# Band attention of a hybrid encoder, from one head at a time to head pairs on the halves of the array

### What does this kernel compute?

```python
logits = jnp.einsum("bnqhd,bnkhd->bnhqk", qc, kb).astype(jnp.float32) * (HEAD_DIM_A ** -0.5) + bias
logits = jnp.where(valid[None, :, None, None, :], logits, NEG_INF)
p = jax.nn.softmax(logits, axis=-1).astype(v.dtype)
o = jnp.einsum("bnhqk,bnkhd->bnqhd", p, vb)
...
logits = jnp.einsum("bqhd,bkhd->bhqk", q, kk).astype(jnp.float32) * (HEAD_DIM_A ** -0.5) + bias
p = jax.nn.softmax(logits, axis=-1).astype(v.dtype)
return jnp.einsum("bhqk,bkhd->bqhd", p, vv).reshape(B, L, WIDTH_A)
```

### What does the change do?

Items of a head pair.

An item is now `(p, t)`: 4 pairs by 5 tiles, 20 items in place of 40.

- `scores` issues two matmuls for a prompt tile, one on each half of the array's rows, into banks 2 and 3. For the decode rows it uses a block-diagonal query tile `qbd` (both heads, 128 x 128, filled by `decode_queries` on DVE and zeroed by POOL), so that one set of three matmuls serves both heads.
- `scale_probs` on DVE divides the probabilities by their sums before they are turned. `head_normalise` is gone.
- `probs` turns both heads' probabilities into banks 4 and 5, and ACT alone copies them out, both heads in one instruction. `probs_out` on DVE is gone.
- `values` has V as the stationary operand (64 columns, one half of the array's columns for each head) and the turned probabilities as the moving one. Its result has features on the partitions, so `pair_out` is gone; `attn_out` reads the result of `values`.
- The order on PE in a step: `scores(k)`, the half unit, `cache_keys` in every fifth step, `probs(k - 1)`, `values(k - 2)`. `AT_A` has 18 steps out of 22, all but those with t = 3. PE waits for the token copies of the keys (`tok_evac`) before the first step and no longer inside `cache_keys`.
- The bias strips of a pair are loaded together; a small table (`spread`) is loaded once per layer and not once.

The result that is computed is the same. Of `scores`, `probs` and `values` only the new lines are shown, since the old ones stand above.

```diff
-        AT_A = [2] + [k for k in range(1, NA + 1) if k % TT in (0, TT - 1)] + [NA + 2]
+        AT_A = [k for k in range(STEPS_A) if k % TT != QT - 1]
...
-        ITEMS_A = [(h, t) for h in range(HA) for t in range(TT)]
+        PAIRS = HA // 2
+        ITEMS_A = [(p, t) for p in range(PAIRS) for t in range(TT)]
         ITEMS_R = [(h, t) for h in range(HR) for t in range(TT)]
         NA, NR = len(ITEMS_A), len(ITEMS_R)
-        STEPS_A = NA + 4
+        STEPS_A = NA + 2
...
                 def attn_out(p):
-                    eng.wait_ge(ot_ps, HA // 2 * l + p + 1)
+                    eng.wait_ge(pv_done, NA * l + TT * (p + 1))
                     nc.scalar.activation(q_rev[:, p, 0:SEQ].rearrange("p (t q) -> p t q", t=QT),
-                                         backwards(ps[:, 7, :].rearrange("p (t q) -> p t q", t=QT), P), ACT.Copy)
-                    nc.scalar.activation(q_rev[:, p, SEQ:TOK], backwards(ps[:, 2, 0:DEC], DEC), ACT.Copy).then_inc(ot_out, 1)
+                                         backwards(ps[:, 6, :].rearrange("p (t q) -> p t q", t=QT), P), ACT.Copy)
+                    nc.scalar.activation(q_rev[:, p, SEQ:TOK], backwards(ps[:, 7, 0:DEC], DEC), ACT.Copy).then_inc(ot_out, 1)
...
+                        w = P * (t + 1)
+                        nc.scalar.activation(pt[:, k % 2, :, 0:w], ps[:, 4:6, 0:w], ACT.Copy).then_inc(pt_out, 1)
...
+                    if t < QT:
+                        for hh in range(2):
+                            e = sc[:, k % 2, hh, 0:P * (t + 1)]
+                            last = nc.scalar.activation(e, e, ACT.Exp, scale=-1.0, bias=least[:, k % 2, hh:hh + 1],
+                                                        accum_out=sums[:, k % 2, hh:hh + 1])
+                    else:
+                        e = sc_dec[:, k % 2, 0:TOK]
+                        last = nc.scalar.activation(e, e, ACT.Exp, scale=-1.0, bias=least[:, k % 2, 0:1],
+                                                    accum_out=sums[:, k % 2, 0:1])
+                    last.then_inc(exped, 1)
...
                 for k in range(STEPS_A):
-                    if k < NA and head_before(k - 1) in range(1, HA, 2):
-                        attn_out(head_before(k - 1) // 2)
-                    if k % (2 * TT) == 1 and k < NA:
-                        cache_keys(k // (2 * TT))
-                    if 0 <= k - 2 < NA and by_act(k - 2):
-                        probs_out(k - 2)
+                    if k >= TT + 2 and (k - 2) % TT == 0:
+                        attn_out((k - 2) // TT - 1)
                     if k < NA:
                         exponentials(k)
+                    if k % TT == 3 and k < NA:
+                        cache_keys(k // TT)
+                    if 1 <= k <= NA:
+                        probs_out(k - 1)
                     if k in AT_A:
                         half_unit(PRE + AT_A.index(k))
...
+                    strip = strips[p % 2]
+                    for hh in range(2):
+                        if t < QT:
+                            r, w = slice(0, P), P * (t + 1)
+                            src, bias, dst = ps[:, 2 + hh, 0:w], strip[:, hh, STRIP - w:STRIP], sc[:, k % 2, hh, 0:w]
+                            c = hh
+                        else:
+                            r = head_rows(hh)
+                            src, bias = ps[r, 2:4, 0:HALF], halves(strip[P - DEC:P, hh, 0:TOK])
+                            dst = halves(sc_dec[r, k % 2, 0:TOK])
+                            c = 0
+                        last = nc.vector.tensor_tensor_reduce(out=dst, in0=src, in1=bias, scale=1.0, scalar=3e38, op0=ALU.add,
+                                                              op1=ALU.min, accum_out=least[r, k % 2, c:c + 1])
+                    last.then_inc(biased, 1)
+                def scale_probs(k):
+                    p, t = ITEMS_A[k]
+                    n = 2 if t < QT else 1
+                    dve.wait_ge(exped, NA * l + k + 1)
+                    nc.vector.reciprocal(rsum[:, k % 2, 0:n], sums[:, k % 2, 0:n]).then_inc(sums_inv, 1)
+                    dve.wait_ge(sums_inv, NA * l + k + 1)
+                    for hh in range(n):
+                        e = sc[:, k % 2, hh, 0:P * (t + 1)] if t < QT else sc_dec[:, k % 2, 0:TOK]
+                        last = nc.vector.tensor_scalar(e, e, rsum[:, k % 2, hh:hh + 1], None, ALU.mult)
+                    last.then_inc(p_scaled, 1)
...
+                for k in range(STEPS_A + 1):
                     if k < NA:
                         add_bias(k)
-                    if 0 <= k - 2 < NA and not by_act(k - 2):
-                        probs_out(k - 2)
-                    if k in AT_A:
-                        half_unit(PRE + AT_A.index(k))
+                    if k - 1 in AT_A:
+                        half_unit(PRE + AT_A.index(k - 1))
+                    if k % TT == 1 and k < NA:
+                        decode_queries(k // TT)
+                    if k < NA:
+                        scale_probs(k)
...
                 def scores(k):
+                    p, t = ITEMS_A[k]
+                    keys = qk[:, 4 + p, :]
+                    waits = [(biased, NA * l + k)] if k else []
                     if t < QT:
                         for semaphore, count in waits:
                             pe.wait_ge(semaphore, count)
+                        for hh in range(2):
+                            hr = head_rows(hh)
+                            last = nc.tensor.matmul(ps[:, 2 + hh, 0:P * (t + 1)], q_rev[hr, p, tok(t)], keys[hr, 0:P * (t + 1)],
+                                                    start=True, stop=True)
                     else:
+                        waits.append((kct_evac, PAIRS * l + p + 1))
+                        waits.append((qbd_ready, PAIRS * l + p + 1))
                         wait_apart(pe, *waits)
+                        q = qbd[:, p % 2, :]
+                        nc.tensor.matmul(ps[:, 2, 0:HALF], q, kc_t[:, 0:HALF], start=True, stop=True)
+                        nc.tensor.matmul(ps[:, 3, 0:SEQ - HALF], q, kc_t[:, HALF:SEQ], start=True, stop=True)
+                        last = nc.tensor.matmul(ps[:, 3, SEQ - HALF:HALF], q, keys[:, SEQ:TOK], start=True, stop=True)
+                    last.then_inc(s_ps, 1)
...
                 def probs(k):
+                    p, t = ITEMS_A[k]
+                    waits = [(p_scaled, NA * l + k + 1)]
+                    if k:
+                        waits.append((pt_out, NA * l + k))
                     wait_apart(pe, *waits)
+                    if t < QT:
+                        for hh in range(2):
+                            for s in range(t + 1):
+                                last = nc.tensor.transpose(ps[:, 4 + hh, P * s:P * s + P], sc[:, k % 2, hh, P * s:P * s + P], ident)
+                    else:
+                        for s in range(QT):
+                            nc.tensor.transpose(ps[:, 4, P * s:P * s + P], sc_dec[:, k % 2, P * s:P * s + P], ident)
+                        last = nc.tensor.transpose(ps[0:DEC, 5, 0:P], sc_dec[:, k % 2, SEQ:TOK], ident)
+                    last.then_inc(pt_ps, 1)
+                def values(k):
+                    p, t = ITEMS_A[k]
+                    waits = [(pt_out, NA * l + k + 1)]
+                    if t == 0 and p:
+                        waits.append((ot_out, PAIRS * l + p))
+                    if t == QT:
+                        waits.append((vc_loaded[p % RING], 16 * (PAIRS // RING) * l + 16 * (p // RING + 1)))
+                    wait_apart(pe, *waits)
                     if t < QT:
                         for s in range(t + 1):
+                            for hh in range(2):
+                                last = nc.tensor.matmul(ps[head_rows(hh), 6, tok(t)], va[:, s, DA * (2 * p + hh):DA * (2 * p + hh) + DA],
+                                                        pt[:, k % 2, hh, P * s:P * s + P], start=s == 0, stop=s == t)
                     else:
                         for s in range(QT):
+                            for hh in range(2):
+                                nc.tensor.matmul(ps[head_rows(hh), 7, 0:DEC], vc_tok[:, p % RING, s, DA * hh:DA * hh + DA],
+                                                 pt[:, k % 2, 0, P * s + DA * hh:P * s + DA * hh + DA], start=s == 0, stop=False)
+                        for hh in range(2):
+                            last = nc.tensor.matmul(ps[head_rows(hh), 7, 0:DEC], va[0:DEC, QT, DA * (2 * p + hh):DA * (2 * p + hh) + DA],
+                                                    pt[0:DEC, k % 2, 1, DA * hh:DA * hh + DA], start=False, stop=True)
                     last.then_inc(pv_done, 1)
...
-                def pair_out(p):
-                    pe.wait_ge(o_normed, HA * l + 2 * p + 2)
-                    pe.wait_ge(biased, NA * l + min(2 * TT * (p + 1) + QT - 1, NA))
-                    for t in range(TT):
-                        r = rows(t)
```

(79 more changed lines are left out.)

182 lines of the change are left out of this document (58 added, 124 removed).

### What did one profiled run look like?

How to read it: one execution, slowest core, us unless ns; L and a number is a source line. 1 busy time by engine, 2 the same in 40 slices (tenths; PEclk the granted TensorE clock), 3 DMA queues, 4 the chain that set the end, 5 groups by cost and what they waited for, 6 DMA issues and landing times.

```text
span 1626.7 us, 30038 instructions
## 1 busy us (share of the span) xinstructions
PE 1595.9 (98%) x11725; PEld 1520.6 (93%) x11725; DVE 743.8 (46%) x1312; ACT 485.6 (30%) x774; POOL 42.6 (3%) x86
## 2 busy tenths in 40 slices
PE   6999999999999999999989999999999999999998
PEld 5998878999999999999989978899999999999998
DVE  5446543674444323443263655447644442244432
ACT  4323333343222112222242243333432221122211
POOL 1001000100000000000000010000000000000000
PEclk9999999999999999999999999999999999999999
DMA  5223220222222312323232132112222232232332
GB/s 176 84 65 108 68 73 27 91 64 83 78 77 82 107 58 77 90 77 107 62 102 78 53 116 76 43 50 85 78 78 77 77 97 84 65 90 77 88 92 72
DMA packets 220131, 131.59 MB, mean 81 GB/s; under 512 B 4408, under 2 KB 213488, under 8 KB 220048
## 3 DMA queue, kind: packets, MB, share of 16 engines
q1 hardware_dynamic: 215200, 114.11, 23.9%
q0 software_dynamic: 4752, 16.34, 3.2%
q10 hardware_dynamic: 96, 0.02, 0.0%
HBM read 122.28 MB, written 8.18 MB: 80 GB/s over the span
## 4 chain that ended last, share of the span: by engine, by line
PE 96%; DVE 2%; DMA 1%; issue 1%; ACT 0%; SPq 0%; DVEq 0%; ACTq 0%; POOLq 0%
PE ps L1140 67%; PE ps L1260 12%; PE ps L1327 3%; PE ps L1371 2%; PE ps L1347 2%; PE ps L1437 1%; PE ps L1452 1%; PE ps L1206 1%; PE ps L1332 1%; PE ps L1379 1%; PE ps L1186 1%; PE ps L1476 1%; PE ps L1273 0%; PE ps L1240 0%; DVE w_lo L710 0%
## 5 line engine op out<-in xcount | busy, mean ns | idle before, releaser
L1140 PE MATMUL ps<-ffn,w_hi 128*128 128x288 f32 x2816 | 489.7, 296 | 0.0
L1140 PEld LDWEIGHTS ps<-ffn,w_hi 128*128 128x128 f32 x2816 | 414.4, 189 | 0.2
L710 DVE TENSOR_TENSOR w_lo<-w_raw,w_hi 128x1024 fp32r<-128x1024 f32 (+1 forms) x192 | 247.8, 1290 | 187.6 <-ACT w_hi L446 187.6
L446 ACT ACTIVATE w_hi<-w_raw 128x1024 fp32r<-128x1024 f32 (+1 forms) x192 | 211.7, 1103 | 313.8 <-PE ps L1140 291.5
L1140 PE MATMUL ps<-ffn,w_lo 128*128 128x288 f32 x1408 | 301.5, 296 | 0.0
L1140 PE MATMUL ps<-act,w_hi 128*128 128x288 f32 x1408 | 244.6, 296 | 0.0
L1140 PE MATMUL ps<-mix,w_hi 128*128 128x288 f32 x1280 | 225.8, 299 | 12.2 <-DVE mix L724 10.3
L1140 PEld LDWEIGHTS ps<-ffn,w_lo 128*128 128x128 f32 x1408 | 226.9, 189 | 0.0
L1260 PE MATMUL ps<-mix,w_hi 128*128 128x288 f32 x1024 | 211.0, 300 | 0.0
L1140 PEld LDWEIGHTS ps<-act,w_hi 128*128 128x128 f32 x1408 | 207.3, 189 | 0.0
L1140 PEld LDWEIGHTS ps<-mix,w_hi 128*128 128x128 f32 x1280 | 189.8, 191 | 14.4 <-DVE mix L724 10.7
(11 more groups left out here) (187 smaller groups left out, 1284.5 us busy)
## 6 DMA issues: line engine op xcount, KB each, us to landing
w_raw<-in_w_in SPq DMA_DIRECT2D x56, 512.0 KB, 3.7
w_raw<-in_w_gate SPq DMA_DIRECT2D x44, 512.0 KB, 3.8
w_raw<-in_w_up SPq DMA_DIRECT2D x44, 512.0 KB, 3.8
w_raw<-in_w_down SPq DMA_DIRECT2D x32, 704.0 KB, 4.4
w_raw<-in_w_out SPq DMA_DIRECT2D x16, 512.0 KB, 3.6
strip<-bias_lines POOLq DMA_DIRECT2D x16, 320.0 KB, 3.5
stage<-in_x_prompt SPq DMA_DIRECT2D x2, 1024.0 KB, 7.0
dmask<-in_decay POOLq DMA_DIRECT2D x8, 256.0 KB, 4.3
```

The source lines that it names most:

```text
L446: nc.scalar.activation(w_hi[:, slot, 0:k, :], w_raw[:, slot, 0:k, :], ACT.Copy).then_inc(hi_done, 1)
L710: nc.vector.tensor_tensor(w_lo[:, slot, 0:k, :], w_raw[:, slot, 0:k, :], w_hi[:, slot, 0:k, :].bitcast(F32), ALU.subtract).then_inc(lo_don ...
L1140: last = nc.tensor.matmul(ps[:, bank + half, 0:HALF], w[:, slot, k, :], src[:, k, part, HALF * half:HALF * half + HALF], start=k == 0 and ...
```

### How fast was the old version?

| | |
|---|---|
| median of 3 runs | 1628.93 us (1628.6 to 1629.54) |
| span of the profiled execution | 1626.7 us; its own time is not told apart from the runs', whose median is 2.2 us longer than the span |
| PE busy | 98% of the span |
| PEld busy | 93% |
| DVE busy | 46% |
| ACT busy | 30% |

### What did the forecast say?

PE's own work was taken as the bound (busy 98%). Per stage 61.0 + 4 x 11.75 + 8.2 + 1.0 + 1.0 + 1.3 = 119.5 us against 138.1, 37.2 less for both layers: 1592 us, forecast 1586 to 1598 (0.50).

### Did it help?

The edit saved 2.2% of the run time.

The changed kernel takes 1592.45 us (median of 4 runs, 1590.49 to 1593.93) against 1628.76 us (median of 4, 1627.59 to 1629.54): a ratio of 0.9775, 95% interval 0.9761 to 0.979. The profiled execution took 1590.49 us with a span of 1588.6; against the profile of before the span shrank by 38.1 us. The four executions of after have spans of 1588.6, 1589.2, 1592.0 and 1592.0 us, so the profiled one is the shortest.

The account below looks back on a forecast made before the run.

Parts of the forecast that it names:

- 18 half units: In each layer's stage, 18 half units on PE at 3.39 us each, 61.0 us.
- scores, per pair: Prompt scores of both heads, fully overlapped on the row halves, cost what one head's cost: 2.94 us per pair.
- decode scores: One set of three matmuls for both heads' decode rows, using all array rows: 1.12 us per pair.
- turning probabilities: Transposes of probabilities on PE: 25 per pair at 0.105 us each, 2.6 us.
- turn of cached keys: PE's turn of the cached keys stays as before, 0.59 us per pair.
- values: Value matmuls, overlapping on the column halves: 4.5 us per pair, with ends of 3.5 and 6.5.
- wait for cached keys: PE waits for ACT's copy, behind the exponentials of t = 3: 2.0 us per pair, 8.2 per layer.
- edges: Per layer, first scores wait 1.0 us for token copies, and PE waits about 1.0 us for `attn_out` at the end.
- row halves one after another: Rival on scores: the two heads' row halves do not overlap, 17 us more, so 1609 us; chance 0.06.
- strict program order: Rival on scores: only a head's second pass overlaps the next head's first, 1600 us; chance 0.05.
- column halves serial: Rival on values: column halves do not run side by side, 2.0 us more per pair, 1604 us; chance 0.17.
- slower: Rival on values: every change of column half empties the array, at 0.2 us each, 1633 us; chance 0.06.

Follow-up runs that it names:

- e3: On e1, a one-column matmul on the whole array put between the two heads' score matmuls of a prompt tile: 1602.76 us, 33.3 above e1.
- e7: On e2, a one-column matmul on the whole array put between the two heads' value matmuls at t = 0, 1 and 2: 1594.92 us, 19.3 above e2.
- e1: On the changed kernel, ACT copies the cached keys ahead of the two exponentials of the step with t = 3: 1569.49 us.
- e4: On the changed kernel, 12 unused transposes of the identity put on PE ahead of the decode scores, where it waits: 1585.32 us.
- e8: On e1, DVE multiplies each tile of probabilities by 1.0 once more ahead of its scaling, with a wait between: 1570.38 us.
- e2: On e1, all value matmuls of one head run before all of the other, not alternating: 1575.59 us, 6.1 above e1.
- e5: On the changed kernel, the copy of the cached keys moved one place later on ACT, behind the copy of turned probabilities: 1595.33 us.

### Why was the prediction right, and where its terms were off?

Predicted were 1592 us and a span 37.2 shorter; measured 1592.45 and 38.1 (36.3 by the medians). The mechanism was that of the forecast, and it is shown. That the number came so close is in part luck: the terms below were wrong by 16.4 us one way and by 17.8 the other. Each is given per unit or pair as in the prediction's sum, measured at the full clock; the last three are totals of both layers:

| term | predicted | measured | error, both layers, us |
|---|---|---|---|
| 18 half units | 3.39 | 3.16 (the first 3.36, the last 3.39) | -7.4 |
| scores, per pair | 2.94 | 2.96 | +0.2 |
| decode scores | 1.12 | 1.08 | -0.3 |
| turning probabilities | 2.6 | 3.82 | +9.8 |
| turn of cached keys | 0.59 | 0.38 | -1.7 |
| values | 4.5 | 3.68 | -6.6 |
| wait for cached keys | 16.4 | 15.1 | -1.3 |
| edges | 4.0 | 3.5 | -0.5 |
| falls of the clock | 0 | 6.4 | +6.4 |

The last column sums to -1.4 where the profiled spans say -0.9; 0.5 us stay unaccounted for.

- **Scores.** Full overlap, taken from the earlier trace rows, is right: 0.42 + 0.63 + 0.85 + 1.06. The rivals "row halves one after another" and "strict program order" fall, by the timeline and by e3.
- **Turning.** The step that failed most: 25 transposes at 0.105 us left out what a phase costs beyond its transposes. The phases took 0.44, 0.66, 0.86, 1.09 and 0.77 us, 0.23 to 0.25 each beyond the transposes. I had counted this price for the scores and the values, not here.
- **Values.** Overlap is right, and the rival "column halves serial" falls by the 0.22 us per block and by e7. Two sizes were off. The pass of 0.107 us sets the pace of a block (in e7 one head alone, with half the loads, takes as long), not the four loads at 0.058 us each (0.23), which come to nearly the same; and a phase pays 0.15 us, not 0.2. The five phases took 0.37, 0.59, 0.81, 1.03 and 0.88 us. The "slower" rival falls with the same rows: alternating the halves costs nothing like 0.155 us per change.
- **Half units.** I took 3.39 us from a unit that was followed by decode scores on half the rows (162.81 to 166.20). Now full-array transposes follow all units but the first and the last of a layer, and 3.13 to 3.19 us remain; the first, with row-half scores behind it, takes 3.36, and the last, with column-half values behind it, 3.39. So some 0.2 us belong to the passage to work on half of the array and not to the unit.
- **Turn of cached keys.** Probably the same: it was followed by transposes on half the rows, and now by others on all. No run separated the two.
- **The wait for the cached keys.** Place, cause and size were right (2.0 us predicted, 1.9 measured), and e1 shows the cause.
- **What the wait brings with it.** Not foreseen, and so put at nothing: the falls of the clock behind four of the eight waits. e1 and e4 show that they come from the holes.
- **DVE.** In the second pair's period of after (186.47 to 212.94, 26.5 us) it is busy 18.4, below the 20 or so of two heads' periods before; e8 shows the room.

The overtaking of the earlier trace rows is met again in e2, now on the column halves. The Trainium skill (TensorE: Matmul & The Clock Gate, Part 3, The mechanism) has matmuls start and end strictly in program order. By that rule one pass at the border of the two heads could overlap at best, and the phase of t = 3 would take 1.75 us, an estimate from 15 passes of 0.107 us and the 0.15; it takes 1.52, so the measurement does not agree.

### What carries over to other kernels?

Here fp32 matmuls on the two row halves or the two column halves of the array cost together what one costs (1.06 us against 1.05, 0.81 against 0.80), if their instructions alternate or stand side by side. With all of one column half ahead of the other they still overlapped in part (e2), and a matmul on the whole array between them ended it (e3, e7). When PE's work shrinks, look for the copies that PE waits for and put them ahead of longer work on their engine: here two lines in another order were worth 23 us, against 36 for the whole change. A wait of PE may cost more than its length, by the half clock behind it. So price a phase together with the passage to the work that follows it, and a hole by its length and the clock behind it.

### What did the runs show of the hardware that was not expected?

- In one trace of each kernel, waits of 1.9 us were followed by half the granted clock four times in eight (after), waits of 2.6 us two times in eight (e5), waits of 0.4 us never (e4); the wait of 5.2 to 5.5 us ahead of the second layer came with it in all traces. Each fall of the stage cost 1.6 us. More work in the hole made the kernel faster, by 7 us between the medians (e4).
- The passage between full-array work and work on half of the rows or columns cost 0.15 to 0.25 us per phase: scores left 0.2 at zero columns, values 0.15, transposes ahead of values 0.23 to 0.25, and a half unit took 3.36 to 3.39 us ahead of scores or values where it took 3.16 ahead of transposes.
- PE ran 3 to 4 value passes of one column half beside matmuls of the other half that stand before them in the program, and started the first of them ahead of three of these (e2).
